# A decoder step on one core: sub-keys stored transposed, first compression layer stored in the order of its use

**Profiler page.** One profiled execution on the slowest core, in us unless ns is written; L12 is line 12 of the kernel. 1 busy time (PEld: TensorE's weight loads), 2 busy tenths in 40 slices (PEclk: granted clock), 3 DMA queues, 4 the chain that ended last, 5 costly groups with the idle time before them and its releaser, 6 DMA issues. The chain is left out here.

```text
span 2491.9 us, 22609 instructions
## 1 busy us (share of the span) xinstructions
PE 1946.2 (78%) x6982; PEld 966.0 (39%) x6982; DVE 1485.1 (60%) x3338; ACT 717.4 (29%) x1732; POOL 1445.0 (58%) x1285
## 2 busy tenths in 40 slices
PE   5989798699878576888868878965768877759766
PEld 4435467344434232555522344452223333313311
DVE  1025357688465553476686456759447777764753
ACT  1111112477656311241112124311123333302111
POOL 2021006667877775568577576754557666456674
PEclk9985699799989888788899878988888999869879
DMA  6232508999999999989999998997889999999897
GB/s 201 102 118 97 186 10 289 376 346 345 363 410 412 396 402 392 350 296 400 362 407 402 386 403 325 343 402 281 286 320 406 363 366 368 359 326 402 292 366 278
DMA packets 253936, 805.63 MB, mean 323 GB/s; under 512 B 41780, under 2 KB 46392, under 8 KB 244344
## 3 DMA queue, kind: packets, MB, share of 16 engines
q0 software_dynamic: 176496, 673.82, 70.8%
q1 hardware_dynamic: 77176, 130.37, 14.7%
q10 hardware_dynamic: 144, 0.00, 0.0%
HBM read 798.37 MB, written 14.04 MB: 326 GB/s over the span
## 5 line engine op out<-in xcount | busy, mean ns | idle before, releaser
L3204 PE MATMUL g_acc<-g_vrow,g_diag 128*128 128x512 f32 (+1 forms) x1524 | 811.7, 669 | 249.8 <-DMA g_vrow<-in_peer_v_dram,f_idx 141.0
L3058 POOL DMA_INDIRECT f_u<-in_peer_u_dram,f_idx x576 | 650.2, 1129 | 471.4 <-DVE g_dot L3145 173.7
L3074 POOL DMA_INDIRECT g_vrow<-in_peer_v_dram,f_idx x576 | 679.5, 1180 | 342.1 <-issue 144.1
L3145 DVE CUSTOM_DVE_ANT_0 f_u<-f_u,f_h 128x1024 f32<-128x1024 f32 x576 | 692.8, 1220 | 202.6 <-DMA f_u<-in_peer_u_dram,f_idx 157.8
L3204 PEld LDWEIGHTS g_acc<-g_vrow,g_diag 128*128 128x128 f32 (+1 forms) x1524 | 279.0, 197 | 698.5 <-issue 527.8
L3118 DVE SCALAR_TENSOR_TENSOR x<-g_vrow,g_w,x 128x1024 f32<-128x1024 f32 x195 | 249.7, 1281 | 98.5 <-DMA g_vrow<-in_peer_v_dram,f_idx 90.4
L3170 ACT ACTIVATE g_diag<-const,g_w 128x128 f32<-128x128 f32 (+1 forms) x381 | 131.9, 379 | 188.0 <-DVE g_w L3101 182.1
L1240 PE MATMUL g_side<-g_slab 128*128 128x512 f32 (+3 forms) x288 | 123.7, 568 | 47.9 <-DMA g_slab<-in_nsa_w_in_dram 47.4
L1100 PE MATMUL g_side<-g_slab 128*128 128x512 f32 x256 | 135.7, 613 | 4.4 <-ACT g_slab L1138 2.5
L2221 PE MATMUL g_side<-g_cmp_kT,g_q_blk 128*32 128x512 f32 x160 | 88.0, 634 | 42.1 <-DVE g_cmp_kT L2352 28.1
L1138 ACT ACTIVATE g_slab<-g_side 64x256 f32<-64x256 f32 x256 | 96.7, 378 | 63.1 <-PE g_side L1089 59.9
(11 more groups left out here) (407 smaller groups left out, 2404.4 us busy)
## 6 DMA issues: line engine op xcount, KB each, us to landing
g_slab<-in_nsa_w_in_dram SPq DMA_DIRECT2D x15, 2048.0 KB, 18.9
g_slab<-in_peer_w_q_dram SPq DMA_DIRECT2D x14, 2048.0 KB, 20.0
mp_w<-in_mlstm_w_in_dram SPq DMA_DIRECT2D x6, 2048.0 KB, 9.9
g_slab<-in_nsa_w_out_dram SPq DMA_DIRECT2D x6, 2048.0 KB, 12.2
f_u<-in_peer_u_dram,f_idx POOLq DMA_INDIRECT x576, 8.2
g_vrow<-in_peer_v_dram,f_idx POOLq DMA_INDIRECT x576, 7.9
g_slab<-in_state_win_kv_dram SPq DMA_DIRECT2D x8, 1024.0 KB, 10.2
out_win_s_dram<-in_state_win_kv_dram SPq DMA_DIRECT2D x1, 8128.0 KB
```

The lines of the kernel that those rows point to most:

```text
L3058: pool.indirect_dma_start(u[:, i % RU, :], None, u_table, bass.IndirectOffsetOnAxis(ap=idx[:, col:col + 1], axis=0), element_offset=layer ...
L3074: pool.indirect_dma_start(vrow[:, i % RV, :], None, v_table, bass.IndirectOffsetOnAxis(ap=idx[:, col:col + 1], axis=0), element_offset=lay ...
L3145: dve.tensor_tensor_reduce(row, row, h[:, t, :], 1.0, 0.0, ALU.mult, ALU.add, dot[:, g % 2, k:k + 1]).then_inc(dotted, 1)
L3204: mm = pe.matmul(acc[0:n, a, :], diag[:, q % (2 * GRP), 0:n], vrow[:, i % RV, a * 512:a * 512 + 512], start=first and on_pe[i] == on_pe[GR ...
```

**Old kernel.**

| What | Value |
|---|---|
| Time, median of 3 runs | 2501.54 us (2490.52 to 2505.1) |
| The profiled execution's own time | 2493.67 us |
| Its span in the trace | 2491.9 us |
| TensorE matmul busy | 1946.2 us (78%) |
| VectorE busy | 1485.1 us (60%) |
| GpSimd busy | 1445.0 us (58%) |
| ScalarE busy | 717.4 us (29%) |
| Queue of the gathers: share of 16 DMA engines | 70.8% |
| Queue of the plain loads and stores | 14.7% |
| Moved over the span | 805.63 MB, mean 323 GB/s |

**Computes.**

```python
def peer_ffn(h, w_q, sub_keys, u_tab, v_tab):        # once per layer
    q = (x @ w_q).reshape(blk, P_HEADS, P_QDIM)
    s1 = jnp.einsum('nhd,hkd->nhk', q[..., :half], sub_keys[:, 0])
    s2 = jnp.einsum('nhd,hkd->nhk', q[..., half:], sub_keys[:, 1])
    ...                                              # top 16 of each, top 16 of the sums: expert, gate
    u = u_tab[expert]
    v = v_tab[expert]
    act = gelu(einsum('nd,nhkd->nhk', x, u))
    return einsum('nhk,nhkd->nd', gate * act, v)

def compressed_branch(q, pos, kv, w1, b1, w2):
    sub = kv.reshape(bsz, kv.shape[1] // CMP_STRIDE, CMP_STRIDE, 2, A_KV, A_DH)
    first = jnp.einsum('bnlcgd,cldh->bncgh', sub, w1[:, :CMP_STRIDE])
    second = jnp.einsum('bnlcgd,cldh->bncgh', sub, w1[:, CMP_STRIDE:])
    hid = gelu(first[:, :-1] + second[:, 1:] + b1)
    ckv = jnp.einsum('bncgh,chd->bncgd', hid, w2)
    ...
```

**Change tried.** The host hands over the sub-keys as (layer, d, head and half, key) and `w1` as (layer, c, partition, step, half, hidden). The kernel then loads each with one plain row per partition: 8 KB for the sub-keys, 4 KB for each of the two parts of `w1`. The transposes of the keys, their copies and their semaphores go. In the first route, TensorE waits instead for the copies of the turned hidden rows, whose banks the next transposes use.

```diff
 class CachedBlocks: load_weights
         for c in range(2):
-            for f in range(2):
-                sp.dma_start(self.w1[:, c, :, f], I["nsa_cmp_w1"][0, c, f * CSTR:(f + 1) * CSTR].rearrange(
-                    "(k l) d h -> (l d) k h", l=2)).then_inc(self.weights_in, 16)
+            sp.dma_start(self.w1[:, c], I["nsa_cmp_w1"][0, c]).then_inc(self.weights_in, 16)
             sp.dma_start(self.w2[:, c], I["nsa_cmp_w2"][0, c]).then_inc(self.weights_in, 16)
...
-    LOADS = 2 * 2 + 2 + 1
+    LOADS = 2 + 2 + 1
 class PromptWork: compress_pe
-        pe.wait_ge(self.cw_in, 16 * 7 * (t + 1))
+        pe.wait_ge(self.cw_in, 16 * 5 * (t + 1))
 class PromptWork: sync
         for c in range(2):
-            for f in range(2):
-                sp.dma_start(self.w1[:, c, :, f], I["nsa_cmp_w1"][0, c, f * CSTR:(f + 1) * CSTR].rearrange(
-                    "(k l) d h -> (l d) k h", l=2)).then_inc(self.cw_in, 16)
+            sp.dma_start(self.w1[:, c], I["nsa_cmp_w1"][0, c]).then_inc(self.cw_in, 16)
...
-            sp.dma_start(route.keys, I["peer_sub_keys"][1].rearrange("h s k d -> k (h s) d")).then_inc(route.keys_in, 16)
+            sp.dma_start(S.keys_T, I["peer_sub_keys"][1]).then_inc(route.keys_in, 16)
 class RouteWork: pe
-            if t == 0 and b in (-2, 0, 2, 4):
-                self.turn_keys(pe, (b + 2) // 2)
 class RouteWork: scores
-            pe.wait_ge(self.keys_copied, 2 * NJ)
+            pe.wait_ge(self.keys_in, 32)
 class RouteWork: act
-        if t == 0:
-            for k in range(NJ):
-                yield from at(p0 - 1 + 2 * k)
-                act.wait_ge(self.keys_turned, NJ + k + 1)
-                act.activation(S.keys_T[:, 4 * k:4 * k + 4, :], S.bank[k % 2].rearrange("p (c k) -> p c k", c=4),
-                               ACT.Copy).then_inc(self.keys_copied, 1)
 class FirstRoute: sync
-        sp.dma_start(self.keys, I["peer_sub_keys"][0].rearrange("h s k d -> k (h s) d")).then_inc(self.keys_in, 16)
+        sp.dma_start(S.keys_T, I["peer_sub_keys"][0]).then_inc(self.keys_in, 16)
 class FirstRoute: pe
         pe.wait_ge(self.keys_in, 16)
-        for k in range(NJ):
-            if k >= 2:
-                pe.wait_ge(self.keys_copied, k - 1)
-            self.turn_keys(pe, k)
-        pe.wait_ge(self.keys_copied, NJ)
+        pe.wait_ge(self.copied, 5)
         for g in range(2):
             S.norm_turn(pe, 0, 0, g)
 class FirstRoute: act
-        for k in range(NJ):
-            act.wait_ge(self.keys_turned, k + 1)
-            act.activation(S.keys_T[:, 4 * k:4 * k + 4, :], self.bank[k % 2].rearrange("p (c k) -> p c k", c=4), ACT.Copy
-                           ).then_inc(self.keys_copied, 1)
+def first_layer_of_blocks(w1):
+    layers = w1.shape[0]
+    w = w1.reshape(layers, 2, 2, CSTR // 2, 2, ADH, ADH)
+    return w.transpose(0, 1, 4, 5, 3, 2, 6).reshape(layers, 2, P, CSTR // 2, 2, ADH)
 def kernel
+    laid_out["peer_sub_keys"] = laid_out["peer_sub_keys"].transpose(0, 4, 1, 2, 3).reshape(-1, PK, HH, PK)
+    laid_out["nsa_cmp_w1"] = first_layer_of_blocks(laid_out["nsa_cmp_w1"])
```

More of the change, by code:

```diff
@@ L1944, in __init__ @@
         self.q_T = place(11264, [P, HH, P])
-        self.keys = place(15504, [P, HH, P])
         self.gain = place(13312, [P, D])
-        self.keys_in, self.keys_turned, self.keys_copied, self.q_stored, self.scored = (
-            st.sem("q_" + n) for n in ("keys_in", "keys_turned", "keys_copied", "stored", "scored"))
+        self.keys_in, self.q_stored, self.scored = (st.sem("q_" + n) for n in ("keys_in", "stored", "scored"))
     PROJ = 10
@@ L2636, with __init__ @@
 class FirstRoute:
-    def __init__(self, st, S, ranks, keys, u_ring, v_ring, more, acc, w_out_in, d_scores):
+    def __init__(self, st, S, ranks, keys_in, u_ring, v_ring, more, acc, w_out_in, d_scores):
         self.S, self.ranks, self.w_out_in = S, ranks, w_out_in
-        self.keys_in, self.keys_turned, self.keys_copied = keys
+        self.keys_in = keys_in
         place = S.slab.place
-        cmp_kT = S.cmp_kT[:].rearrange("p b a k -> p (b a k)")
         cmp_v = S.cmp_v[:].rearrange("p b g -> p (b g)")
@@ L2651, in __init__ @@
         self.q_TL = place(12800, [P, 4, P + NDEC])
-        self.keys = inside(cmp_kT, 0, [P, HH, P])
         self.gain = inside(cmp_v, 0, [P, D])
@@ L2684, in out @@
         mm.then_inc(self.summed, 1)
[L2686 to L2689, removed]
     def project(self, pe, j):
@@ L2946, in __init__ @@
         self.route = RouteWork(st, S, self.proj, self.ranks)
-        keys = (self.route.keys_in, self.route.keys_turned, self.route.keys_copied)
-        self.first = FirstRoute(st, S, self.ranks, keys, u_ring, v_ring, more, acc, w_out_in, d_scores)
+        self.first = FirstRoute(st, S, self.ranks, self.route.keys_in, u_ring, v_ring, more, acc, w_out_in, d_scores)
         self.cached = CachedBlocks(st, S, self.first, [more[:, 0], more[:, 1]])
@@ L3350 @@
     arrays, I, O = {}, {}, {}
-    for name, value in {**inputs, "const": CONST}.items():
+    laid_out = {**inputs, "const": CONST}
+    laid_out["peer_sub_keys"] = laid_out["peer_sub_keys"].transpose(0, 4, 1, 2, 3).reshape(-1, PK, HH, PK)
+    laid_out["nsa_cmp_w1"] = first_layer_of_blocks(laid_out["nsa_cmp_w1"])
+    for name, value in laid_out.items():
         a = np.ascontiguousarray(value)
```

**After the run.** The kernel now needs 1.4% less time.

The kernel took 2463.59 us (median of 4 runs, 2459.57 to 2469.93) beside 2500.47 us before (4 runs, 2490.52 to 2505.1): ratio 0.986, 95% interval 0.9821 to 0.9899, 37 us less. The profiled execution after spans 2464.8 us, that of before 2491.9 us, so 27 us can be followed through the two traces.

The account below looks back on a forecast made before the run. The DMA engines were taken as the limit while first-layer weights load, with late loads stopping in-order TensorE. Gains of 2 (keys), 6 (DMA time) and 13 us (waits) sum to 21 us: 2481 us, between 2462 and 2499.

Parts of the forecast that it names:

- most of both waits would go: TensorE's waits of 17.2 us before the cached blocks and 23.2 us before the prompt's first layer would mostly go.
- only a third of the 40 us of waits would be kept, 13 us: Behind both waits TensorE is busy 93% and 88%, so a third of the waits was counted as gain, 13 us.
- The room itself: Behind the waits, DMA share 0.92 and 0.93 against 1.035 leaves 20 and 17 us that can be caught up.
- Six us of DMA time from fewer packets: First-layer loads: each takes 4.7 us of sixteen engines, 2.6 us at the gathers' rate; three loads save about 6 us.
- Two us from the key transposes: Before the first route, rows ready at 302.85 us are transposed only from 304.88 us; these 2 us should be kept.
- The third load and the second set of key transposes as nothing: Later in the kernel, the second layer-1 load and the other key transposes were counted as no gain.
- the loads and the output weights behind them would hold up gathered rows: At all three places, loads and output weights delay gathered rows some 5 us each: about 2515 us; slower, chance 0.07.

**Why the prediction was right about the cause and low in size.**

The main cause of the measured gain of 37 us (2500.5 to 2463.6 us) is that TensorE no longer waits for the compression's first layer, `w1`, at two places of its program: before the cached blocks and before prompt tile 0 it had stood idle for 17.2 and 23.2 us. A load of `w1` had been 4096 pieces of 256 bytes, which shared the DMA engines with the gathers one piece for one (993 against 993 in 10 us) and so took over 40 us; as 256 pieces of 4 KB it lands in about 8 us, before TensorE asks. With this half of the change alone the kernel took 2464.2 us (ratio 0.9838, 0.978 to 0.9895). With the small pieces put back, read into a scratch array by nobody, it took 2468.2 us when they stood behind `w1` in the queue and 2505.7 us (ratio 1.0019 to before) when they stood in front of it. The wait counts, the packets hardly.

The prediction, 2481 us within 2462 to 2499, had the sum 2 + 6 + 13 us. Point by point:

- **That most of both waits would go** was right. Both went entirely.
- **That only a third of the 40 us of waits would be kept, 13 us,** is the term that was mis-sized, and its reason was wrong. In the two traces the same gathered column is ahead by 0.6 us before the first place, 17.4 us just before the second and 33 us behind it: about 32 us of the 40 were kept. The argument had been that transfers go on during a wait, so that only the room behind it, where the DMA engines were busy to 0.92 and 0.93, could be won, and that a TensorE busy to 93% and 88% there would leave little of this room. First, the transfers go on only until the buffers are full: GpSimd, which issues the gathers, then stood still for 10.9 us at the first wait and 19.3 us at the second. Second, what is lost in a wait comes back only if the columns behind it run faster than they would without it, and they didn't: 45 of them in 170 us with the wait in front and 46 without it, 51 and 51 in 160 us. A TensorE that is busy behind the wait is a reason why the wait is lost, not why little can be won. The first wait of 17.2 us came back whole, as a step of 18.7 us.
- **The room itself,** worked out as 20 and 17 us, 37 in all, came near the 32 us. That agreement is partly luck: at the second place 15.6 us is what is left of the wait of 23.2 us, 3.4 us more for 32 matmuls that ran at a granted clock of 0.50 behind it (7.00 us in place of 3.65), and 11.5 us less for new waits.
- **Six us of DMA time from fewer packets:** the time was saved, 5.9 us of sixteen engines, but as a term of the sum it isn't seen. The third load shrank like the others and the lead did not grow there, and with all the old pieces read again, behind `w1`, the kernel took 2468.2 us (2461.7 to 2478.6), which the spread doesn't tell from 2463.6.
- **Two us from the key transposes** were won where the prediction saw them and lost again right behind: the matmuls that follow ran at half the clock, and that stage became 0.9 us longer (the last section has the numbers). With the keys alone the ratio was 1.0001 (0.9972 to 1.003), which is too wide to show either.
- **The third load and the second set of key transposes as nothing** was right as far as the runs show. Before prompt tile 1's first layer TensorE's wait was 1.35 us before and after, and it ended by a copy of ScalarE. In 1417 to 1427 us before, the gathers' queue was less loaded (a gather landed in under 8 us, against 13 us in 970 to 980 us), and `w1` had most of the turns, 2745 against 643, so that each of its four reads landed in about 13 us:

```profile
q0 software_dynamic: 643, 2.34, 63.0%
q1 hardware_dynamic: 2745, 1.07, 46.3%
...
g_slab<-in_nsa_cmp_w_dram SPq DMA_DIRECT2D x4, 256.0 KB, 13.3
```

- **That the loads and the output weights behind them would hold up gathered rows,** the way to a slower kernel, came in part. Behind the second place TensorE waited eight times for gathered rows after the change, 11.5 us in all (at most 2.3 us each), where it had not waited for any before. These waits took back part of the second wait, and no more than that. How much of them is the output weights, which now come at 948 us in place of 975 us, and how much the emptier buffers, no run tells apart.

The direction and the main cause were right. That 2463.6 us lies inside the stated range, less than 2 us from its end, is owed to the width of the range: the sum came out 16 us short, with two of its three terms not to be found in the time.

What stays open: in the traced pair the lead fell from 33 to 26.4 us in the last 36 columns, while the medians differ by 37 us; one pair of executions can't tell whether that is more than chance. With `w1` in 2048 pieces of 512 bytes the kernel took 2476.3 us, 12 us more than with whole rows; TensorE waited 3.6 us for `w1` there, and the rest isn't explained.

**What to carry to other kernels.**

When a load shares the DMA engines with another busy stream, count its pieces as well as its bytes: its time is about its pieces times the other stream's time for one, so a 1 MB load in 256-byte pieces took as long as 15 MB of gathers (4096 turns of 3.6 KB). Then ask which engine meets the load in program order and when; store the operand on the host in rows as long as the other stream's, or issue it early enough, so that it lands before that engine asks. Count also the pieces of other loads that stand in front of it in its queue. A high DMA share during a wait is no proof that the wait is free: look whether the issuing engine still issues, and whether the work behind the wait can run faster than it would without it. Where it can't, the whole wait is lost (17.2 us of wait cost 18.7 us here); where full buffers spare later waits, subtract those (23.2 us cost 15.6 us).

**What the runs showed of the hardware that was not expected.**

Work that is taken away can cost clock. The key transposes had stood between the VectorE instruction that writes the normalised rows and the transposes of these rows. Before, the rows' transposes began 2.03 us behind the end of that instruction (302.85 to 304.88 us), after the change 0.15 us behind it (301.17 to 301.32 us): 1.9 us won, as forecast. But TensorE, which the key transposes had kept busy, now waited 2.67 us for the rows, and the 128 matmuls that follow took 17.09 us (from 303.42 us) in place of these 14.53 us:

```profile
306.76 14.53 PE L2695 MATMUL g_acc<-g_slab,g_vrow 128*128 128x128 f32 x128 [0.79 <-issue]
```

The windows of the kernel before (PE, PEld, DVE, ACT, POOL busy, granted clock, DMA share, GB/s):

```profile
304.00:308.00 4.00, 2.53 (x21) 2.13 (x20) 0.00 (x0) 1.91 (x4) 0.00 (x0) 1.00 1.05 388
308.00:312.00 4.00, 4.00 (x38) 4.00 (x38) 0.00 (x0) 0.00 (x0) 0.00 (x0) 1.00 0.31 112
```

and of the kernel after:

```profile
304.00:308.00 4.00, 4.00 (x20) 4.00 (x20) 0.00 (x0) 0.00 (x0) 0.00 (x0) 0.50 0.67 246
308.00:312.00 4.00, 4.00 (x35) 4.00 (x34) 0.00 (x0) 0.00 (x0) 0.00 (x0) 0.90 0.00 0
```

Before, the granted clock stayed at 1.00 (2.4 GHz); after, it was 0.50 (1.2 GHz) from 304 to 308 us, with 20 matmuls done in those 4 us where 38 fit at the full clock. From the end of the VectorE instruction to the end of the 128 matmuls it is 18.44 us before and 19.34 us after: the 1.9 us are gone, and 0.9 us with them. All five traces of kernels whose keys are turned on the host show the wait of 2.67 us, the clock of 0.50 and about 19.3 us; with `w1` alone changed, where the keys are turned on the chip, it is 18.44 us and the clock stays at 1.00.

That the first gathered column nevertheless came 0.8 us sooner after the change has to do with an earlier lead: TensorE was already 1.6 us ahead at its 100th matmul, at 52 us, long before the sub-keys are read at 279 us. Executions differ by as much: with `w1` alone changed the same column came 2.8 us later than before.
